# Gate products: two passes of one weight tile joined into one of 512 columns

### What does this kernel compute?

```python
h = rms_norm(x, g_mix[l])
parts = jnp.split(h @ w_in[l], IN_OFFSETS, axis=-1)
(..., merge_l) = parts
...
gates = jax.nn.sigmoid((merge_l + b_merge[l]).astype(jnp.float32)).astype(x.dtype)
g_nsa, g_fox, g_mem_br = jnp.split(gates, N_MIXERS, axis=-1)
merged = (g_nsa * (o_nsa @ w_branch_nsa[l])
          + g_fox * (o_fox @ w_branch_fox[l])
          + g_mem_br * (o_mem @ w_branch_mem[l]))
x = x + merged @ w_out[l]
```

### What was edited?

The high and the low part of the input are laid side by side in one buffer of shape 2 x 8 x 256, so that one pass of 512 columns takes both. Its first half lands in the first half of the bank and its second half in the second. The pass with the low weights is added to the first half. VectorE then adds the two halves with a reduction over a strided view and writes the sum where the gate goes, and the tanh works in place there. The places of the 24 sums in VectorE's queue are in the diff.

```diff
@@ -118,7 +118,8 @@
         raw_xT = xn[:, :, :].rearrange("p b n -> p (b n)").rearrange("p (c t) -> p c t", t=T)
         hT = sb("hT", [P, KC, T])
 
-        hT_parts = hT_high, _ = rounded("hT_high", "xs", 0, [P, KC, T]), rounded("hT_low", "hT", 0, [P, KC, T])
+        hT_both = rounded("hT_both", "xs", 0, [P, 2, KC, T])
+        hT_parts = hT_high, _ = hT_both[:, 0], hT_both[:, 1]
         mT = sb("mT", [P, KC, T])
         mergedT = mT
         ident = sb("ident", [P, P])
@@ -284,7 +285,8 @@
         norm_step, prob_ready, probT_done, probT_ready = (sem(n) for n in (
             "norm_step", "prob_ready", "probT_done", "probT_ready"))
         heads_done, heads_copied = sem("heads_done"), sem("heads_copied")
-        merge_done, merge_tanh, gate_ready = sem("merge_done"), sem("merge_tanh"), sem("gate_ready")
+        merge_done, merge_summed, merge_tanh, gate_ready = (sem(n) for n in (
+            "merge_done", "merge_summed", "merge_tanh", "gate_ready"))
         branch_done, branch_read, merged_ready = sem("branch_done"), sem("branch_read"), sem("merged_ready")
         merged_high_ready, merged_low_ready = sem("merged_high_ready"), sem("merged_low_ready")
         out_done, x2_ready = sem("out_done"), sem("x2_ready")
@@ -796,8 +798,8 @@
 
             def gate_tanh(m):
 
-                a.wait_ge(merge_done, m + 1)
-                a.activation(gates[:, m, :], ps[:, 6 + m % 2, 0:T], ACT.Tanh, scale=0.5, bias=bmerge[:, m:m + 1]
+                a.wait_ge(merge_summed, m + 1)
+                a.activation(gates[:, m, :], gates[:, m, :], ACT.Tanh, scale=0.5, bias=bmerge[:, m:m + 1]
                              ).then_inc(merge_tanh, 1)
                 if m + 2 < MT:
                     high_of_merge(m + 2)
@@ -1106,6 +1108,12 @@
             v.reciprocal(glg[:], glg[:]).then_inc(gl_step, 1)
             v.wait_ge(forget_act, 2)
             v.scalar_tensor_tensor(logf[:], fz[:, 0], 0.0, fz[:, 3], ALU.min, ALU.subtract).then_inc(forget_step, 1)
+            def sum_of_tile(m):
+
+                v.wait_ge(merge_done, m + 1)
+                both = ps[:, 6 + m % 2, :].rearrange("p (k t) -> p t k", k=2)
+                v.tensor_reduce(gates[:, m, :], both, AX, ALU.add).then_inc(merge_summed, 1)
+
             def gate_of_tile(m):
 
                 v.wait_ge(merge_tanh, m + 1)
@@ -1152,9 +1160,11 @@
                 i = v.tensor_tensor(zs[:, kv, :, 0:NCMP], z[:, kv, 0:2 * NCMP].rearrange("p (g n) -> p g n", g=2),
                                     zt[:, 2, kv, 0:2 * NCMP].rearrange("p (g n) -> p g n", g=2), ALU.mult)
             i.then_inc(z_ready, 1)
+            sum_of_tile(0)
             gate_of_tile(0)
             low_of_merge(2)
 
+            sum_of_tile(1)
             gate_of_tile(1)
             low_of_merge(3)
             v.wait_ge(sc_done, 1)
@@ -1169,6 +1179,7 @@
             v.tensor_reduce(cst[:, 0], scm, AX, ALU.max).then_inc(sc_step, 1)
             v.wait_ge(sc_step, 2)
             v.tensor_tensor(scm, scm, cst[:, 0].to_broadcast(wide), ALU.subtract).then_inc(sc_step, 1)
+            sum_of_tile(2)
             v.wait_ge(sc_exp, 1)
             v.tensor_tensor(sce, sce, cone[:, :, :, 0:NCMP].to_broadcast(wide), ALU.mult).then_inc(sc_step, 1)
             v.wait_ge(sc_step, 4)
@@ -1182,6 +1193,7 @@
                             glg[:].rearrange("p b (h k) -> p b h k", k=3)[:, :, :, 0], ALU.mult).then_inc(sc_step, 1)
             v.wait_ge(sc_step, 8)
             v.tensor_tensor(pc[:, :, :, 0:NCMP], sce, cst[:, 1].to_broadcast(wide), ALU.mult).then_inc(pc_ready, 1)
+            sum_of_tile(3)
             gate_of_tile(2)
             low_of_merge(PRE)
             gate_of_tile(PRE - 1)
@@ -1247,12 +1259,15 @@
                 if p and tiles_of(p - 1)[0] >= MT:
                     branch_of_tile(tiles_of(p - 1)[3])
                 if merging:
+                    sum_of_tile(tiles[0])
                     if tiles[0] + 2 < MT:
                         low_of_merge(tiles[0] + 2)
                     gate_of_tile(tiles[0])
                 else:
                     branch_of_tile(tiles[0])
                     branch_of_tile(tiles[1])
+                if merging:
+                    sum_of_tile(tiles[1])
                 for u in (2 * p, 2 * p + 1):
                     normalised(u)
                 if merging:
@@ -1663,7 +1678,7 @@
                     bank = ps[:, 6 + j // 2 % 2, T * (j % 2):T * (j % 2) + T]
                     t.wait_ge(branch_read, 2 * KC if j < 4 else 2 * KC + j // 2 * 2 - 2)
                 elif m - 2 < MT:
-                    t.wait_ge(merge_tanh, m - 1)
+                    t.wait_ge(merge_summed, m - 1)
                 else:
                     t.wait_ge(branch_read, m - MT - 1)
                 w = group(at[name]).rearrange("p (c n) -> p c n", c=4)
@@ -1691,11 +1706,11 @@
                 if half == 0:
                     t.wait_ge(tile_low_ready, m + 1)
                     if m >= 2:
-                        t.wait_ge(merge_tanh, m - 1)
-                w = high_of_tile(m), low_of_tile(m)
+                        t.wait_ge(merge_summed, m - 1)
+                both = ps[:, 6 + m % 2, :].rearrange("p (k t) -> p k t", k=2)
                 for c in range(4 * half, 4 * half + 4):
-                    i = split_mm(ps[:, 6 + m % 2, 0:T], [k[:, c, :] for k in w], [k[:, c, :] for k in hT_parts],
-                                 c == 0, c == KC - 1)
+                    mm(both, high_of_tile(m)[:, c, :], hT_both[:, :, c, :], start=c == 0, stop=False)
+                    i = mm(both[:, 0, :], low_of_tile(m)[:, c, :], hT_parts[0][:, c, :], start=False, stop=c == KC - 1)
                 if half == 1:
                     i.then_inc(merge_done, 1)
                     if m % 4 == 3:
```

### Where does the old version spend its time?

One profiled execution on the slowest core, in us unless ns is written; L12 is line 12 of the kernel. 1 busy time (PEld: TensorE's weight loads), 2 busy tenths in 40 slices (PEclk: granted clock), 3 DMA queues, 4 the chain that ended last, 5 costly groups with the idle time before them and its releaser, 6 DMA issues.

```text
span 1259.4 us, 15232 instructions
## 1 busy us (share of the span) xinstructions
PE 1182.2 (94%) x6200; PEld 600.0 (48%) x6200; DVE 409.2 (32%) x817; ACT 238.9 (19%) x482; POOL 6.1 (0%) x25
## 2 busy tenths in 40 slices
PE   7999999999999999999999898999999989989997
PEld 6889888878743333333333333333333333333332
DVE  7742567457322222222222122222222222222223
ACT  7543365424400000000000000000100000000002
POOL 1000000000000000000000000000000000000000
PEclk9999899999999999999999999999999999999999
DMA  9645432218999999999999999999999999999994
GB/s 331 236 118 174 161 135 102 100 67 306 383 405 419 425 426 415 433 433 431 430 432 431 430 432 432 432 431 430 431 431 428 432 432 431 430 430 432 428 430 194
DMA packets 45435, 450.75 MB, mean 358 GB/s; under 512 B 10132, under 2 KB 11444, under 8 KB 30548
## 3 DMA queue, kind: packets, MB, share of 16 engines
q1 hardware_dynamic: 45364, 449.71, 85.9%
HBM read 448.64 MB, written 1.05 MB: 357 GB/s over the span
## 4 chain that ended last, share of the span: by engine, by line
PE 61%; DMA 35%; DVE 2%; issue 1%; ACT 1%; SPq 0%; DVEq 0%
DMA ring<-in_w_gate_up 21%; PE ps L2034 21%; PE ps L2074 10%; DMA extra<-in_w_gate_up 9%; PE ps L1577 5%; PE ps L1579 4%; PE ps L1578 4%; PE ps L1671 3%; PE ps L1986 3%; DMA ring<-in_w_down 3%; PE ps L1949 2%; DMA ring<-in_w_in 1%; PE ps L2056 1%; PE ps L1823 1%; PE ps L1854 1%
## 5 line engine op out<-in xcount | busy, mean ns | idle before, releaser
L1416 DVE TENSOR_TENSOR xs<-ps,xs 128x1024 f32<-128x1024 f32 x64 | 78.2, 1224 | 540.2 <-PE ps L1986 540.2
L2034 PE MATMUL ps<-ring,mT 128*64 128x512 f32 x768 | 181.3, 611 | 21.3 <-DMA ring<-in_w_gate_up 18.7
L2034 PE MATMUL ps<-ring,hT 128*64 128x512 f32 x768 | 176.3, 597 | 16.6 <-DMA ring<-in_w_gate_up 16.6
L2074 PE MATMUL ps<-ring,early 128*64 128x512 f32 x768 | 170.3, 595 | 0.3 <-DMA ring<-in_w_down 0.3
L939 ACT ACTIVATE early<-ps 128x512 f32<-128x512 f32 x32 | 19.1, 597 | 591.4 <-PE ps L2056 591.3
L2034 PEld LDWEIGHTS ps<-ring,mT 128*64 128x64 f32 x768 | 54.6, 139 | 137.0 <-issue 127.2
L2034 PEld LDWEIGHTS ps<-ring,hT 128*64 128x64 f32 x768 | 52.8, 136 | 127.3 <-issue 115.0
L2074 PEld LDWEIGHTS ps<-ring,early 128*64 128x64 f32 x768 | 53.0, 137 | 100.5 <-issue 99.3
L1577 PE MATMUL ps<-hT_high,ring_high 128*128 128x256 f32 x288 | 85.0, 295 | 1.2 <-PE ps L1579 0.9
L1578 PE MATMUL ps<-hT_low,ring_high 128*128 128x256 f32 x288 | 82.6, 287 | 0.0
L1579 PE MATMUL ps<-hT_high,ring_low 128*128 128x256 f32 x288 | 82.4, 286 | 0.0
(11 more groups left out here) (305 smaller groups left out, 1266.7 us busy)
## 6 DMA issues: line engine op xcount, KB each, us to landing
ring<-in_w_gate_up SPq DMA_DIRECT2D x39, 4096.0 KB, 29.9
ring<-in_w_down SPq DMA_DIRECT2D x19, 4096.0 KB, 29.8
extra<-in_w_gate_up SPq DMA_DIRECT2D x13, 4096.0 KB, 30.2
ring<-in_w_gate_up SPq DMA_DIRECT2D x18, 2048.0 KB, 12.3
extra<-in_w_down SPq DMA_DIRECT2D x7, 4096.0 KB, 29.7
ring<-in_w_in SPq DMA_DIRECT2D x11, 2048.0 KB, 8.3
ring<-in_w_down SPq DMA_DIRECT2D x9, 2048.0 KB, 29.1
extra<-in_w_gate_up SPq DMA_DIRECT2D x5, 2048.0 KB, 10.7
```

Source lines behind the costliest of these rows:

```text
L1416: v.tensor_tensor(xs[:, b, :], ps[:, bank:bank + 2, :].rearrange("p h n -> p (h n)"), xs[:, b, :], ALU.add).then_inc(signal, 1)
L2034: i = mm(ps[half, k, :], x_of[:, c, :], every_other(block, h), start=c == 0, stop=c == KC - 1)
L2074: i = mm(ps[half, 5, :], lhs, w[:, 1024 * r + 512 * h:1024 * r + 512 * h + 512], start=s == 0 and r == 0, stop=s == 1 and r == 3)
```

### How long did it take before?

| what | value |
|---|---|
| time, median of 3 (lowest, highest) | 1260.92 us (1259.64, 1262.35) |
| time of the profiled execution | 1261.15 us |
| span of the profiled execution | 1259.4 us |
| TensorE, VectorE, ScalarE busy in the span | 1182.2, 409.2, 238.9 us |
| 180 to 200 us: TensorE, VectorE, ScalarE busy | 19.70, 14.07, 11.47 us |
| 180 to 200 us: granted clock of TensorE, DMA share | 1.00, 0.37 |
| 140 to 160 us: TensorE, VectorE, ScalarE busy | 18.39, 11.47, 9.20 us |
| tanh of the gates, 24 times | 0.474 us each, 128.3 to 235.1 us |

### What was predicted before the run?

TensorE was taken to bound the kernel where the change acts. 1.3 to 2.5 us less for passes and about 1.05 more for later copies gave 0.3 to 1.5 us faster: 1260.2 us, range 1257.3 to 1263.8.

### What happened to the run time?

The edit hardly moved the run time (+0.29%).

With the change the kernel takes 1265.20 us (median of 12 runs, 1263.74 to 1267.77); the kernel before, run beside it, 1262.16 us (12 runs). The ratio is 1.0029 with a 95% interval of 1.0019 to 1.0039: slower by 2.4 to 4.9 us. The profiled execution has a span of 1262.4 us against 1259.4.

What follows compares the result with a forecast made beforehand.

Steps and rivals of the forecast that it cites:

- TensorE bounds the stage, and what it loses reaches the end: Where the change acts, TensorE is busy 19.70 of 20 us; a saving or stall there should reach the end whole.
- Two passes of 256 columns cost 0.24 us, one of 512 costs 0.233, or 0.227 at best, saving 1.3 to 2.5 us: Per weight chunk, 0.36 us becomes about 0.353: 1.3 us saved over 24 tiles of 8 chunks, 2.5 at 0.227.
- A sum near 0.7 us, with room for it on VectorE: 24 sums of 128x512, each near 0.7 us, put 16 us more on VectorE, which has room in a pair.
- The copy of pcT 0.75 us later: Ahead of the pairs, pcT's copy stands behind tile 3's tanh; TensorE, already idle 1.06 us there, loses 0.75 us.
- The copies of the compressed keys 0.3 us later: Ahead of the pairs, the copies of the compressed keys were put at 0.3 us of added time.
- Between the pairs the later tanh fits into slack: Each tanh starts some 0.75 us later, ScalarE's work in order behind it; between the pairs slack takes that delay.
- The strongest way to the slower side: Second sum precedes both normalisations in VectorE's order; 0.5 us in ten pairs gives 1264.5 us. Slower by over 0.2%: chance 0.20.

### Why was the prediction wrong?

The kernel was forecast at 1260.2 us, 1257.3 to 1263.8, most likely without a difference; it took 1265.20 us against 1262.16 before.

**The main cause.** The new VectorE sum of 0.684 us stands between TensorE's last pass of a gate tile and ScalarE's tanh, and ScalarE's queue is in order: behind the first tanh of each pair stand the rounding of the next weights, the copies of the transposed probabilities and the exponentials, for which TensorE waits before the next pair's scores. In the 95 us of the pairs, TensorE's waits on ScalarE rose from 1.3 to 5.3 us. With the tanh taken off the sum, and all 24 reductions still done by VectorE, they were 1.4 us and the kernel took 1259.60 us, 0.9984 of the kernel before (0.9972 to 0.9995). With a copy of 0.425 us in the sum's place they were 2.7 us and the time 1.0010 of before (1.0000 to 1.0021).

**TensorE bounds the stage, and what it loses reaches the end: right for the kernel before.** Over nine pairs, 18 of the 24 tiles, the kernel after took 85.43 us against 84.30, and this 1.13 us at the end of the pairs was still 1.13 us at the transfers of the expert stage 200 us later; behind them spells of half clock at different places keep the two traces from being compared. With the change TensorE no longer bounds every pair, as its waits show.

**Two passes of 256 columns cost 0.24 us, one of 512 costs 0.233, or 0.227 at best, saving 1.3 to 2.5 us: right.** Chunks went from 0.36 to 0.347 us, 0.013 times 192 = 2.5 us. The nine pairs shortened by 1.3 us in the two kernels whose tanh did not wait for a sum, which makes 1.7 us for 24 tiles; the chunks of 18 tiles would give 1.9. The Trainium skill's page "TensorE: Matmul & The Clock Gate", section "Back-to-back issue gap", gives for an isolated pass a gap of its columns over the clock plus about 2.5 ns. By that a join would save 2.5 ns a chunk, an estimate of 0.5 us for 192; the trace has 13 ns a chunk, so here the measurement decides.

**A sum near 0.7 us, with room for it on VectorE: right.** It took 0.684 us, and sums that nobody waited for left the nine pairs at 83.00 us against 83.04 without any. The Trainium skill's page "VectorE: DVE Perf Modes", section "The TRN2 errata — SBUF-src ops pay a fixed extra latency per instruction", has 120 cycles plus one per element at 0.96 GHz for an operation out of PSUM. That estimates 658 ns for 512 elements and 392 for 256, and the traces, with 684 and 425, agree within 9%.

**The copy of pcT 0.75 us later: right.** TensorE's idle time before the first scores went from 1.06 to 1.82 us.

**The copies of the compressed keys 0.3 us later: wrong, with little effect.** From the start of the stage's first products the keys' scores came after 10.86 us before (120.96 to 131.82) and 10.73 us after (121.30 to 132.03). Two tiles of faster passes give 0.2 us, so at most 0.1 us was lost.

**Between the pairs the later tanh fits into slack: the step that failed.** It was argued, and never read off as a chain. Before, the last exponential was out 0.4 us ahead of the scores that wait for it in three pairs, 0.2 us ahead at the memory heads, 1.2 to 1.4 us ahead in four other cases, and at the second pair's scores TensorE already waited 0.24 us. The sum with its handover adds 0.73 us to ScalarE's side, and the faster passes take another 0.1 us from TensorE's side. So the delay fitted where the slack was long and not elsewhere: TensorE came to wait about 0.4 us in each of the three pairs, 0.61 us at the memory heads and 1.10 instead of 0.24 us at the second pair's scores. The waits on the exponentials, put at nothing, became 2.9 us more, and 0.4 us came on a copy of transposed probabilities. With 2.9 us for them the forecast's sum, 0.3 to 1.5 us faster, turns into 1.4 to 2.6 us slower; the measured interval is 2.4 to 4.9.

**The strongest way to the slower side, the second sum ahead of the normalisations at 0.5 us a pair: the size came near by luck, the mechanism is wrong.** With all sums at their places and nobody waiting for them, the nine pairs took no longer than without sums (83.00 and 83.04 us), so the place itself delayed nothing. With the second sum moved behind the normalisations the kernel took 1279.67 us, 1.0141 of before, because the second tanh, the rounding behind it and VectorE's own next work all came later.

**What stays open.** From the stage's first products to the transfers at 436 us the trace of before took 314.84 us and that of after 315.63; with the 1.7 to 1.8 us that a spell of lower clock (granted 0.80 and 0.78 between 132 and 140 us) cost only the trace of before, the stage lost about 2.5 us. The waits less the passes, 4.0 less 1.7, give 2.3. The medians differ by 3.0. The rest is inside the interval, and no run here places it: the mean granted clock was 0.989 over the 12 executions after, and 0.992 over the 22 executions of the kernel before that stood beside later runs. Nor is it known why the kernel without any sums, whose nine pairs were 1.26 us shorter, took the same whole time as the kernel before (0.9998, 0.9985 to 1.0011).

### What carries over to other kernels?

Work moved off the bounding engine isn't free because another engine has idle time: ask which in-order queue it delays, and follow that queue to the next thing for which the bounding engine waits. A slack must be read as a number, the end of the last piece of that queue against the start of the consumer, before a delay of similar size is called absorbed; here 0.4 us in every second pair stood against 0.83. And where the slack differs from one round to the next, each is read. A change that gains 13 ns a chunk on one engine, 0.1 us a tile, can carry less than that in new waits.

### What did the runs show that I had not expected?

VectorE and ScalarE form a loop around TensorE that is near its limit in these pairs. With the 0.95 us rounding moved behind the exponentials, which seems to help them, the kernel took 1282.44 us, 21.7 us over the kernel before and, by the ratios (1.0176 against 1.0029), some 18.5 us over the changed kernel, as VectorE's low part, the normalisations and the next maxima hang on it. With one 0.68 us sum of each pair moved behind the normalisations, some 2 to 4 us later, it took 1279.67 us, 18.6 us over the kernel before and some 14 us over the changed kernel.
